# A hybrid S5 / RG-LRU decoder layer on eight cores: GpSimd keeps the casts and write-backs of the weights, SyncE fetches them again, and parts of the order are changed

### Which function is being tuned?

```
h = rms_norm(x, g_mix);  z = h @ w_in + b_in          # u_a 512, u_b 1024, gate_a 1024, gate_b 1024 columns
y_a = s5(u_a)        # 32 groups, 64 complex states: scan, C, skip, gelu, sigmoid(z @ w_glu) gate
y_b = rglru(u_b)     # causal conv of 4 taps, sigmoid gates r and i, h_t = a_t h_{t-1} + b_t
merged = sigmoid(gate_a) * (y_a @ w_a_out) + sigmoid(gate_b) * (y_b @ w_b_out)
x = x + merged @ w_o
x = x + (silu(h2 @ w_ffn_gate) * (h2 @ w_ffn_up)) @ w_ffn_down        # h2 = rms_norm(x, g_ffn), hidden 2816
x = x + sigmoid(rms_norm(x) @ w_ple_gate + b) * rms_norm(p @ w_ple, g_ple)
out = rms_norm(x, g_final)
```

### What does the change do?

1. GpSimd issues only the casts of first uses and their write-backs. A write-back now stands four steps ahead of the first use (or four behind the cast's issue), and waits for the cast's landing on GpSimd. SyncE issues the 192 later fetches, each at the very step that frees its buffer. A cast stands up to four steps behind the freeing step. Each buffer has one semaphore for casts and one for fetches.
2. Opening: the four norm tiles overlap (sums of squares write to four different buffers), `lam` and `k2` move behind them, `k5` is split so that the first S5 half (`sxm` 0, `sxa` 0, `sxb` 0) starts before the second RG-LRU pair is finished. `lc` 6 and 7 go ahead of `sya` 2.
3. Second gates of block 0: a new step `h0` computes them ahead of `glm` into free buffers, so `mg0` keeps the product with w_b_out alone.
4. Block 1: `ua`, `ub` and the last transposes move from `mg0`/`wo` into the FFN of block 0, and the pairs of the RG-LRU and the S5 halves take other slots.
5. Norm transition: `nt` 1 goes ahead of `we` 3, and `ffh` takes tiles 1 and 2 first, then tile 0.
6. Embedding tiles `pe` 0 to 3 move from D7 to D10 to D2, D3, D8 and D9; two `ua` slabs of block b+2 are fetched ahead of the `pg` slabs.
7. `sym`: the two matmuls of 128 rows of a pair of groups stand together, then the four of 64 rows, alternating between the lower and the upper 64.

```diff
-CONV = []
+HALF_COLS = ((1, 2), (0,))
...
-                    ("ri", 2), ("ri", 3), ("lt", 2), ("lt", 3), ("ub", 4), ("ub", 5), ("sxm", 0), ("lg", 1), ("sxa", 0), ("sxb", 0), ("g0", 0), ("g0", 1), ("cv", 1), ("sxc", 0), ("sxd", 0), ("le", 1), ("cv", 1),
+                    ("ri", 2), ("ri", 3), ("sxa", 0), ("sxb", 0), ("lt", 2), ("lt", 3), ("lg", 1), ("ub", 4), ("ub", 5), ("g0", 0), ("g0", 1), ("sxc", 0), ("sxd", 0), ("le", 1),
...
-        for i in range(4):
-            at.setdefault(f"D{7 + i}", []).extend((("pe", b, i, 0), ("pq", b, i, 0), ("pa", b, i, 0)))
+        for i, slot in enumerate(("D2", "D3", "D8", "D9")):
+            at.setdefault(slot, []).extend((("pe", b, i, 0), ("pq", b, i, 0), ("pa", b, i, 0)))
...
         add("wo", b, 3)
+        add("nt", b, 0, 1)
         add("we", b, 3)
         add("nq", b, 0, 3)
-        add("nt", b, 0, 1)
...
-        add("ffh", b, 0)
+        add("ffh", b, 0, 0)
         add("nt", b, 0, 2)
         add("nt", b, 0, 3)
-        add("ffh", b, 1)
+        add("ffh", b, 0, 1)
+        add("ffh", b, 1, 0)
+        add("ffh", b, 1, 1)
...
+        if kind == "pg" and i == 0 and b + 2 < NB:
+            for q in range(2):
+                add(("ua", b + 2, q), E_UA + q, 2048, ("ua", b + 2, 2 * q + 1))
...
-        issue_at.setdefault((dn_steps[end - 1] if isinstance(end, int) else step_of[end]) + 2, []).append(n)
-            put_at.setdefault(first_use[key], []).append(n)
+        free = dn_steps[end - 1] if isinstance(end, int) else step_of[end]
+        if n in copied or slabs[n][0] < 0:
+            begun[n] = min(free + 4, max(used[n] - 1, free))
+            cast_at.setdefault(begun[n], []).append(n)
+        else:
+            fetch_at.setdefault(free, []).append(n)
+    for n in copied:
+        put_at.setdefault(max(used[n] - 4, begun.get(n, -4) + 4), []).append(n)
...
         @block.sync
         def sp(e):
+            def fetch(n):
+                entry, size = slabs[n]
+                slot_free(e, n)
+                slot, k = copy_of[entry]
+                e.wait_ge(dcopy[slot], 16 * k)
+                e.dma_start(out=slots[n % NSLOT][:, 0:size], in_=wb_d[entry][:, 0:size]).then_inc(dfetch[n % NSLOT], 16)
+
             for n, (kind, b, i, j) in enumerate(steps):
-                for k in put_at.get(n, []):
-                    entry, size = slabs[k]
-                    e.wait_ge(dslab[k % NSLOT], 16 * (k // NSLOT + 1))
-                    e.dma_start(out=wb_d[entry][:, 0:size], in_=slots[k % NSLOT][:, 0:size]).then_inc(dcopy[k % NSLOT], 16)
...
+                for k in fetch_at.get(n, []):
+                    fetch(k)
...
-                for k in issue_at.get(n, []):
+                for k in put_at.get(n, []):
+                    entry, size = slabs[k]
+                    e.wait_ge(*landed(k))
+                    e.dma_start(out=wb_d[entry][:, 0:size], in_=slots[k % NSLOT][:, 0:size]).then_inc(dcopy[k % NSLOT], 16)
+                for k in cast_at.get(n, []):
                     issue(k)
...
-                    if i >= 2:
+                    if b > 0 and i >= 2:
                         e.wait_ge(*fill_of(("xT", b, i - 2)))
...
-                    e.activation(out=xn[i % 2], in_=xs, func=AF.Square, accum_out=stat[:, i:i + 1]).then_inc(xq_a, 1)
+                    e.activation(out=xn[i % 2] if b > 0 else S(i).bitcast(BF16), in_=xs, func=AF.Square, accum_out=stat[:, i:i + 1]).then_inc(xq_a, 1)
```

192 lines of the change are left out of this document (104 added, 88 removed), and 29 rows, old and new, of tables (at, out).

### Where does the old version spend its time?

One profiled execution on the slowest core, in us unless ns is written; L12 is line 12 of the kernel. 1 busy time (PEld: TensorE's weight loads), 2 busy tenths in 40 slices (PEclk: granted clock), 3 DMA queues, 4 the chain that ended last, 5 costly groups with the idle time before them and its releaser, 6 DMA issues.

```text
span 1315.1 us, 17959 instructions; the slowest of 8 cores (1287.8 to 1315.1 us)
## 1 busy us (share of the span) xinstructions
PE 1052.8 (80%) x5632; PEld 496.5 (38%) x5632; DVE 644.8 (49%) x959; ACT 505.6 (38%) x727; POOL 269.3 (20%) x479
## 2 busy tenths in 40 slices
PE   0635549887787848899998989898988989989985
PEld 0222224353233313344543434344534434454432
DVE  5396856245627215474574354463774354322135
ACT  2545352334444215323575244223855142221123
POOL 4112011211112212211221242111213132111121
PEclk9867569998878979898998999989998999999998
DMA  8883176999957795853442544834433447354421
GB/s 181 128 199 52 22 189 154 214 219 236 219 117 177 158 246 173 235 190 96 147 165 90 144 168 119 301 114 139 151 107 106 143 145 288 112 170 151 144 88 65
DMA packets 94827, 205.88 MB, mean 157 GB/s; under 512 B 41936, under 2 KB 46096, under 8 KB 94736
## 3 DMA queue, kind: packets, MB, share of 16 engines
q0 software_dynamic: 37568, 133.81, 39.6%
q1 hardware_dynamic: 56736, 70.34, 17.9%
q10 hardware_dynamic: 432, 0.59, 0.2%
HBM read 193.79 MB, written 45.61 MB: 182 GB/s over the span
## 4 chain that ended last, share of the span: by engine, by line
PE 50%; DVE 15%; issue 11%; DMA 8%; ACT 8%; POOL 3%; SPq 3%; DVEq 1%; ACTq 0%; POOLq 0%
PE ps L722 26%; PE ps L891 4%; DMA w_bf<-slot 4%; PE ps L834 3%; PE ps L871 3%; PE ps L846 3%; PE ps L861 3%; DVE lcx L1225 2%; PE ps L796 2%; PE ps L793 1%; DMA u_rows<-w 1%; PE ps L729 1%; ACT hm L902 1%; DVE h L1066 1%; POOL A L690 1%
## 5 line engine op out<-in xcount | busy, mean ns | idle before, releaser
L722 PE MATMUL ps<-h,slot 128*128 128x512 bf16 x1216 | 282.6, 392 | 4.8 <-DVE hid L1355 2.6
L722 PE MATMUL ps<-hm,slot 128*128 128x512 bf16 x896 | 226.2, 404 | 22.8 <-ACT hm L902 22.8
L642 POOL DMA_DIRECT2D slot<-w_bf x192 | 104.1, 543 | 395.1 <-PE ps L722 285.8
L722 PEld LDWEIGHTS ps<-h,slot 128*128 128x128 bf16 x1216 | 121.3, 101 | 158.8 <-issue 27.0
L1355 DVE TENSOR_TENSOR hid<-ftmp,ps 128x512 bf16<-128x512 f32 x88 | 59.8, 684 | 177.4 <-ACT ftmp L902 100.2
L722 PEld LDWEIGHTS ps<-hm,slot 128*128 128x128 bf16 x896 | 90.3, 103 | 142.2 <-issue 53.0
L902 ACT ACTIVATE hid<-ps,hcol 128x512 f32<-128x512 f32 x64 | 43.4, 686 | 127.3 <-PE ps L722 127.3
L642 POOL DMA_DIRECT2D slot<-wall x64 | 34.9, 550 | 269.3 <-DMA w_bf<-slot 167.1
L861 PE MATMUL ps<-slot,hid 128*128 128x512 bf16 x384 | 88.2, 387 | 0.0
L902 ACT ACTIVATE ftmp<-ps 128x512 f32<-128x512 f32 x88 | 51.6, 597 | 83.2 <-PE ps L722 68.8
L902 ACT ACTIVATE hm<-ps,hcol 128x512 f32<-128x512 f32 x48 | 31.5, 686 | 126.2 <-POOL A L690 74.5
(11 more groups left out here) (172 smaller groups left out, 1414.6 us busy)
## 6 DMA issues: line engine op xcount, KB each, us to landing
slot<-w_bf POOLq DMA_DIRECT2D x186, 512.0 KB, 4.8
slot<-wall POOLq DMA_DIRECT2D x62, 512.0 KB, 10.3
w_bf<-slot SPq DMA_DIRECT2D x62, 512.0 KB, 11.3
x_res<-x SPq DMA_DIRECT2D x16, 512.0 KB, 9.3
out<-x_res SPq DMA_DIRECT2D x16, 512.0 KB, 4.7
stmp<-x SPq DMA_DIRECT2D x12, 512.0 KB, 8.2
gB<-gains SPq DMA_DIRECT2D x8, 512.0 KB, 8.3
u_rows<-w SPq DMA_DIRECT2D x8, 256.0 KB, 8.1
```

The costliest lines, as they stand in the source:

```text
L642: e.dma_start(out=slots[n % NSLOT][:, 0:size], in_=src[:, 0:size]).then_inc(dslab[n % NSLOT], 16)
L722: mm = e.matmul(bank, lhsT=w[:, c0 + k * step:c0 + k * step + 128], rhs=rhs(k), start=(k == 0), stop=(k == kt - 1))
```

### What were the times without the change?

| | |
|---|---|
| median of 3 runs | 1327.72 us (1318.34 to 1330.16) |
| time of the profiled execution | 1316.66 us |
| its span, slowest core | 1315.1 us |
| spans of the 8 cores | 1287.8 to 1315.1 us |
| TensorE busy | 1052.8 us (80%), granted clock 0.91 in the mean |
| VectorE / ScalarE / GpSimd busy | 644.8 / 505.6 / 269.3 us |
| DMA queue of GpSimd (software) / of SyncE (hardware) | 133.81 / 70.34 MB |

### Faster or slower?

The edit saved 4.5% of the run time.

The changed kernel takes 1266.07 us (median of 4, 1260.38 to 1270.77) where the kernel before takes 1325.87 (4 runs): a ratio of 0.9553, 95% interval 0.949 to 0.9616. The profiled execution took 1268.65 us, its slowest core, core 2, spans 1267.1 us, against 1315.1 of core 5 before: 48 us less, where the prediction's sum was 80. The forecast time of 1247 is missed by 19 us, inside the range of 1212 to 1290. In some executions the cores of one die run at a lower granted clock and the time is some per cent longer; the ratios and intervals leave these out.

A forecast was written before the change was run, and what follows sets the result against it. Bound by engine chains in the opening, then the DMA-heavy first weight pass, with short waits later; 51 (block 0) + 27 + 2 - 5 = 75, plus 5 for clock, take 1316.7 to 1237, by the median 1247 us; range 1212 to 1290.

The forecast's parts named there:

- The opening, k6 and gle: Start of block 0: ua starts at 27.5 us instead of 40.4, k6 ends at 123 instead of 144.2, gle at 191 instead of 201.3.
- pa0 to ffh: Block 0, 74.7 us before: 27.6 of gates, ua/ub and a wait go; ffh starts at 242 instead of 276.4, 34 us earlier.
- the 3 us for the DMA floor: Block 0, pa0 to ffh: 3 us added because twelve casts and sixteen write-backs fall into some 60 us.
- The rest of block 0: FFN and down projection: DMA share rises to 0.93, 213 us instead of 230, 17 us gained, so 51 with the 34 before.
- The 198 us of DMA work: Block 0's FFN and down projection: 0.87 of 148.8 and 0.84 of 81.4 us are DMA work that does not shrink.
- The 5 us for the granted clock: Block 0's FFN and down projection: 5 us gained, as fewer gaps mean fewer falls from clocks of 0.87 and 0.84.
- The Trainium skill's rule: Block 0 from 276 to 506 us: moving DMAs between issuing engines changes nothing, making the forecast some 17 us later.
- Rival B: Block 0's first pass: DMA engines bind at the old share (0.86), gain 34 instead of 51 us, 1264 us; chance 0.20.
- Rival D: SyncE's order binds: each of 12 scratch turns exposes 5 of its 9.3 us, 1302 us; chance 0.07.
- rival E: GpSimd waits in order for cast landings ahead of roots and casts; eight exposed cancel the gain, ten give 1346 us; chance 0.07.
- The 5 us for all turns: SyncE's scratch turns with fetches behind them: cost of 5 us in all, bounds 0 and 12 turns by 9.3.
- Blocks 1 to 3: After block 0: 32 us of waits at mg, ffh, norms and embedding tiles go, less 5, so 27; sym adds 2, bounds 0 to 10.

The follow-up runs named there:

- e1_xl_early: Changed kernel with block 1's first two x tiles loaded right behind lg 3, ahead of SyncE's fetch; no ratio given, executions 1253.45 to 1365.45 us.
- e6_puts_sync: Changed kernel with only the write-backs moved from GpSimd's queue to SyncE's, ahead of its fetches; 1256.76 us, ratio 0.9529 to the kernel before.
- e3_hold: Changed kernel with one added GpSimd wait, at each bo of block 1, for SyncE's z_rows writes to land; ratio 0.9674 to the kernel before.
- e8_table_undone: Changed kernel with the old table of places for blocks 1 and 2 beside block 0; ratio 0.9484 to the kernel before.
- e11_places_and_puts: Changed kernel with write-backs on SyncE at first use, block 1's first x tiles behind lg 3, and the old places beside block 0; 1247.04 us, ratio 0.945.
- e7_ff_recast: Changed kernel with the FFN's 22 slabs cast anew in each block and never written back; one run, 1275.77 us.
- e13_sym_alone: Kernel before with only the new order of the matmuls within sym; ratio 0.9814 to the kernel before.

### Why the prediction came out as it did

- **The opening, k6 and gle**: right, to 1 us for `ua` (27.0) and `k6` (123.9) and 3 us for `gle` (188.1).
- **pa0 to ffh**: 59.3 us instead of 51. The matmuls that were to go went. What was missing is a term for the x tiles of block 1: the fetch ahead of them on SyncE, an instruction of a moved step on a queue that I had not followed past the step, cost 15.25 us of wait. e1_xl_early shows it, and with the same transfers its stretch takes 44.4 us (187.6 to 232.0). So the 3 us for the DMA floor were not too few, and that `ffh` came within 5 us of the forecast is two errors that partly cancel.
- **The rest of block 0**: the step that failed. It said that the DMA share would rise to 0.93 since the refills of GpSimd no longer stand behind late write-backs, so 213 us. It fell to 0.81 and 0.80, and the stretch took 252.4. In the mean of the cores the stretch takes 241 us, 28 more than forecast. 11 of them are shown to come from write-backs and casts in one queue, which makes the scratch turns long (29.6 us, against 11.0 in e6_puts_sync and 8.2 in e3_hold); with the whole division undone the stretch is shorter by 11 us too, and another 12 are gained ahead of `ffh`. A second part of the step failed too: the new slots, which were to take the waits for ScalarE out of the FFN, made them longer, and by e8_table_undone the new places cost 16 us of block 0. These amounts overlap (e11_places_and_puts), and with none of the edits did `pg` reach the 455 forecast. That roots behind casts cost the 11.10 us is read from the traces; no run has tested it. The 198 us of DMA work were right: 0.81 of 163.9 and 0.80 of 88.5 are 204. The 5 us for the granted clock were placed here and did not come: it went from 0.87 and 0.84 to 0.85 and 0.83.
- **The Trainium skill's rule** that spreading DMAs over issuing engines gives no bandwidth ("DMA: Bandwidth & Descriptors", Rules for kernel authors) would have made it 1264, near the 1266 measured, but not for that reason. Who issues what did change the time, to the worse: between e6_puts_sync and the changed kernel, where only the engine of the write-backs differs, the share fell from 0.88 and 0.90 to 0.81 and 0.80 and `pg` came 11 us later in the mean of the cores. What grew is the time that small transfers wait.
- **Rival B** has the number (1264) and not the cause. It took block 0 at the old share of 0.86; the share fell under that, and by e7_ff_recast the DMA engines' work does not bind there. Its marker in block 0 (`pg` after 470) was met with a share lower than it named.
- **Rival D** and **rival E** named the two mechanisms that did act, both in block 0 alone: SyncE's turns, one of them near 30 us where 9.3 were assumed, and a root behind a cast of GpSimd. The 5 us for all turns were worked out with the price of a quiet turn; one turn alone cost TensorE 19.39 us. Behind `pg` of block 0 the price was not too low: there TensorE waits for fetches 3.9 us in all.
- **Blocks 1 to 3**: 27 for the places and waits, 2 for `sym`. The second was mis-sized, beyond its own upper bound of 10: 17 to 20 us on the slowest cores, 13.5 to 16 in the mean. The earlier trace rows shows that a group of three takes 0.29 us, and not that each matmul of it takes 0.1, as the prediction has it. The fall of the clock behind nearly each `sym` was in the trace of the kernel before, unread. What is left of the gain, 21 to 24 us, is near what the other terms were to give together (27 less 5 for the turns). That is luck in part: in the mean of the cores the division of the queues gave 6 us of it instead of 10, and the new places beside block 0 cost 6. TensorE's waits behind `pg` of block 0 fell by some 20 us, those of 3.40 at `ffh` and of 5.25 for a fetch to under 2.4.
- **The markers** "no wait over 3 us at the embedding tiles" (the longest is 2.58) and "no DMA wait in the first `mg`" of blocks 1 and 2 held; waits of 1.06 and 2.31 us for a fetch stand at later tiles of `mg`. "`pg` near 455 with a share over 0.9" was missed.

### What carries over to other kernels?

A transfer of many small packets was slow here by what the other queue was doing, not by its own bytes: before a bulk stream is moved to another engine's queue, look for small transfers with somebody waiting, and at what will then run beside them. Price an operation on TensorE by its whole stretch, and by the granted clock of the few us behind it too. Where a change of queues meets two kinds of stages, a first pass and later ones, give each its own term. And when two kernels are compared stage by stage, take all cores: the slowest core of one execution overstated an effect by up to 12 us here.

### What did the runs show of the hardware?

- The counts fit small and large packets that share the engines by turns of packets, not of bytes. With 1,742 packets of GpSimd's queue beside them, SyncE's 2,176 took the whole 30 us of the turn (32 KB landed in 16.5 us); beside 292 they took 8.2 us (4.0). That is about what one large packet ahead of each small one gives, by an estimate: 128 packets of 128 bytes per engine, by 0.25 us of engine time for a q0 packet (0.907 x 30 us x 16 / 1,742), are 32 us. The Trainium skill ("DMA: Bandwidth & Descriptors", Queues, rings and completion order) says that each engine goes round its queue rows by packets, each packet of several descriptors. The two counts agree with turns of equal number; whether the profile counts the same packets no run here shows.
- A pair of groups of `sym` takes 0.33 us when matmuls on rows 0 to 63 and 64 to 127 alternate, and 0.60 in the old order. The Trainium skill ("TensorEngine Tiling (Array Packing)", Key Properties) says that a change of mode drains TensorE and that different tiles run in parallel; both point to this gain, and no run here parts them.
- The granted clock fell behind 58 of 64 stretches of 4.8 to 5.6 us in which TensorE was shown busy with the matmuls of 64 columns of the old `sym`. Behind the stretches of 2.6 to 2.8 us that took their place it fell in 9 of 32 cases in the changed kernel and in none of 32 in e13_sym_alone. Why in those 9, all beside the FFN, is open.

Left open: which part of the 6 us (16 on the slowest core) that the new division gains in blocks 1 to 3 comes from fetches at the freeing step and which from SyncE as such; and what a root that does not stand behind GpSimd's casts would give, which was not tried.
